# Hybrid encoder block: two weight blocks loaded into freed space, two bias loads and the query silus one step later, one low part moved

**Trace summary.** How to read it: one execution, slowest core, us unless ns; L and a number is a source line. 1 busy time by engine, 2 the same in 40 slices (tenths; PEclk the granted TensorE clock), 3 DMA queues, 4 the chain that set the end, 5 groups by cost and what they waited for, 6 DMA issues and landing times.

```text
span 469.6 us, 7375 instructions; the slowest of 8 cores (455.7 to 469.6 us)
## 1 busy us (share of the span) xinstructions
PE 434.4 (92%) x2784; PEld 377.4 (80%) x2784; DVE 346.0 (74%) x508; ACT 292.0 (62%) x493; POOL 37.7 (8%) x46
## 2 busy tenths in 40 slices
PE   2999999999999879999999979998889899999982
PEld 2979999999988769999999746787667688888862
DVE  4966747865888961538659867856898899999785
ACT  5914776557142662735438865667678788687695
POOL 0001205310000691000000000000000000000000
PEclk9998999999999985999999987999999999999998
DMA  7825165541121231064622999669699999999901
GB/s 236 290 68 157 25 112 112 96 63 45 47 89 46 91 136 47 1 225 123 213 91 73 292 347 344 243 210 282 225 279 354 342 334 315 337 335 330 314 7 45
DMA packets 27428, 85.97 MB, mean 183 GB/s; under 512 B 2656, under 2 KB 7040, under 8 KB 27392
## 3 DMA queue, kind: packets, MB, share of 16 engines
q1 hardware_dynamic: 21312, 76.43, 49.4%
q0 software_dynamic: 4736, 4.19, 5.7%
q10 hardware_dynamic: 1344, 4.87, 3.7%
HBM read 84.94 MB, written 0.54 MB: 182 GB/s over the span
## 4 chain that ended last, share of the span: by engine, by line
PE 56%; DVE 21%; ACT 9%; DMA 5%; issue 4%; DVEq 4%; ACTq 1%; SPq 0%
PE acc L1752 12%; PE acc L1556 8%; PE pair_b L1752 6%; DVE kvb L1200 5%; PE one L1593 4%; DMA raw<-blocks 4%; DVE w L641 3%; PE pair_a L1556 3%; PE acc L1542 3%; PE pair_a L1609 2%; DVE Y L1334 2%; DVE solved L1331 2%; ACT gcb L933 2%; PE acc L1550 2%; ACT L809 2%
## 5 line engine op out<-in xcount | busy, mean ns | idle before, releaser
L637 ACT ACTIVATE w<-raw 128x1024 fp32r<-128x1024 f32 x62 | 63.4, 1054 | 25.8 <-DMA raw<-blocks 22.1
L641 DVE TENSOR_TENSOR w<-raw,w 128x1024 fp32r<-128x1024 f32 x62 | 74.0, 1221 | 6.2 <-ACT w L637 6.1
L641 DVE TENSOR_TENSOR wl<-raw,wl 128x1024 fp32r<-128x1024 f32 x54 | 63.4, 1218 | 4.4 <-ACT wl L637 4.3
L1556 PE MATMUL acc<-h_new,w 128*128 128x320 f32 x328 | 58.6, 332 | 0.0
L1556 PEld LDWEIGHTS acc<-h_new,w 128*128 128x128 f32 x328 | 53.6, 205 | 0.1
L637 ACT ACTIVATE wl<-raw 128x1024 fp32r<-128x1024 f32 x54 | 53.3, 1053 | 0.1
L1752 PE MATMUL acc<-wl,hT 128*128 128x512 f32 x192 | 46.8, 393 | 1.3 <-DVE wl L641 1.2
L1752 PEld LDWEIGHTS acc<-wl,hT 128*128 128x128 f32 x192 | 35.5, 188 | 10.1 <-issue 1.8
L1200 DVE SCALAR_TENSOR_TENSOR kvb<-convin,params,kvb 128x1024 f32<-128x1024 f32 x24 | 31.1, 1294 | 3.3 <-ACT kvb L885 1.5
L1556 PE MATMUL pair_a<-h_new,w 128*128 128x320 f32 x184 | 29.3, 309 | 0.0
L809 ACT ACT_TABLE_LOAD x17 | 21.8, 1283 | 9.9 <-DVE kvb L1200 8.3
(11 more groups left out here) (306 smaller groups left out, 859.5 us busy)
## 6 DMA issues: line engine op xcount, KB each, us to landing
raw<-blocks SPq DMA_DIRECT2D x136, 512.0 KB, 11.8
x_sb<-x_t SPq DMA_DIRECT2D x8, 512.0 KB, 10.2
bias<-bias ACTq DMA_DIRECT2D x4, 640.0 KB, 7.4
gcb<-consts POOLq DMA_DIRECT2D x4, 512.0 KB, 5.2
gcb<-gc_rows POOLq DMA_DIRECT2D x4, 512.0 KB, 11.9
gain<-gains ACTq DMA_DIRECT2D x3, 512.0 KB, 9.2
x_res<-x_own ACTq DMA_DIRECT2D x1, 512.0 KB, 6.8
out<-out_sb SPq DMA_DIRECT2D x2, 256.0 KB, 2.2
```

Source lines behind the costliest of these rows:

```text
L637: nc.scalar.activation(w_part(n, 0), raw_block(n), ACT.Copy).then_inc(hi_made, 1)
L641: nc.vector.tensor_tensor(w_part(n, 1), raw_block(n), w_part(n, 0).bitcast(f32), ALU.subtract).then_inc(lo_made, 1)
L1556: last = mm(bank_of(j)[:, :job.width], w_part(n, a)[:, part * P:(part + 1) * P], h, start=(first and a + b == 0), stop=(end and a == 1))
```

**Timings so far.**

- median of 3 runs: 472.43 us (471.36 to 472.45)
- the profiled execution: 471.43 us
- its span, slowest core (core 6): 469.6 us
- spans of the eight cores: 455.7 to 469.6 us
- busy share of the span, core 6: PE 92%, PEld 80%, DVE 74%, ACT 62%, POOL 8%
- moved by DMA, core 6: 85.97 MB, 183 GB/s over the span
- ScalarE's wait for blocks ahead of L637, rows of w<-raw: 25.8 us of idle, 22.1 of it ended by a DMA

**Computes.**

```python
h = rmsnorm(x, g_mix)
proj = h @ w_in        # mixer A q|k|v, mixer B q|k|v (pre-conv), z, beta, decay, branch gates a|b
y_a = chunked_band_attention(q_a, k_a, v_a, rel_bias)   # 8 heads, band of 9 chunks of 64, bias
c = silu(causal_depthwise_conv(conv_in, conv_w))        # q_b, k_b, v_b of mixer B
o_b = gated_delta_rule(q_b, k_b, v_b, g, beta)          # chunks of 64, triangular solve, scan
y_b = rmsnorm(o_b, w_onorm) * silu(z)
merged = sigmoid(gate_a) * (y_a @ w_branch_a) + sigmoid(gate_b) * (y_b @ w_branch_b)
x = x + merged @ w_out
h = rmsnorm(x, g_ffn);  x = x + (silu(gate) * up) @ w_down      # d_ff 2816
x = x + sigmoid(rmsnorm(x, g_ple) @ w_ple_gate) * (p @ w_ple_proj)
return rmsnorm(x, g_final)
```

**Patch.**

- Blocks 24 and 25 (the first two of z) get raw slots of their own at 114 K and 118 K, where the inverse's levels (`Tc`, `Ns32`, `Ns64`) lay, used once; their load waits for the end of the inverse, `tt_final`. Blocks 26 to 34 take the nine slots that 24 to 32 had, and so on; in SP's order 27 now stands where 25 stood, 28 for 26, 26 for 24, followed by 24, 25 and 29.
- `cq`, which lay in that space, moves into the second conv buffer (100.5 K), with a drain of VectorE ahead of the copy into it.
- The stage `kq` on ScalarE waits for the low part of block 25, since `oq` lies where block 24 is loaded.
- The third bias load is put one step later (step 64), the fourth in step 66.
- ScalarE does the silu of a `conv_q` one step later; the silu of v's last feature thereby comes ahead of that of the first query feature, and `SILUS_OF_V` is 8 instead of 9.
- VectorE makes the low part of block 51 after `yT_lo` (and after `gated_b(1)`) instead of ahead of it.

```diff
-RAW_SLOT = [n % EARLY_RAW if n < N_WIDE else (n - N_WIDE + EARLY_RAW) % RAW for n in range(MORE_AT[0])]
-_in_turn = [(MORE_AT[0] - N_WIDE + EARLY_RAW + s) % RAW for s in range(RAW)]
-for _n in range(MORE_AT[0], N_BLOCKS):
+ONCE_AT = (N_WIDE, N_WIDE + 1)
+ONCE = RAW + len(MORE_AT)
+RAW_SLOT = [n % EARLY_RAW for n in range(N_WIDE)] + [ONCE + s for s in range(len(ONCE_AT))]
+_in_turn = [(EARLY_RAW + s) % RAW for s in range(RAW)]
+for _n in range(N_WIDE + len(ONCE_AT), N_BLOCKS):
...
-    for n, step in enumerate((c0 + 10, c0 + 16, last + 2, last + 2)):
+    for n, step in enumerate((c0 + 10, c0 + 16, last + 3, ATTENTION0 - 1)):
         put(step, "bias", n)
...
-    SILU_ORDER += [JOBS[j].feature for j in (ENDED[_step - 2] if _step > 1 else ()) if JOBS[j].kind == "conv_q"]
+    SILU_ORDER += [JOBS[j].feature for j in (ENDED[_step - 3] if _step > 2 else ()) if JOBS[j].kind == "conv_q"]
...
-        t = n - N_WIDE - 1
+        if n in ONCE_AT:
+            return LEVELS0 + 9
+        t = raw_slot(n) - EARLY_RAW - 1
...
-    first = N_WIDE + WIDE_RAW
+    first = N_WIDE + WIDE_RAW + len(ONCE_AT)
...
-        cq = at("cq", [P, Q_COLS], f32, 121 * K)
+        cq = at("cq", [P, Q_COLS], f32, 100.5 * K)
...
-        raw += [at(f"raw{RAW + s}", [P, 1024], f32, o * K) for s, o in enumerate((128, 132, 136, 8, 12, 124))]
+        raw += [at(f"raw{RAW + s}", [P, 1024], f32, o * K) for s, o in enumerate((128, 132, 136, 8, 12, 124, 114, 118))]
...
+                elif n in ONCE_AT:
+                    sp.wait_ge(tt_final, ROUNDS)
                 elif last is None:
 
-                    t = n - N_WIDE - 1
+                    t = raw_slot(n) - EARLY_RAW - 1
...
                     if name == "kq":
                         act.wait_ge(kq_ready, 1)
                         log_exp()
+                        lo_wait(act, ONCE_AT[-1])
                         square_sums(q_ps, oq, ssq)
...
-                for j in ended_before(step - 1) if step else ():
+                for j in ended_before(step - 2) if step > 1 else ():
                     if JOBS[j].kind == "conv_q":
                         silu(JOBS[j].feature)
...
                         dst = cq[:, :]
+                        dve.drain()
...
-            ahead.to(FIRST_LATE - 1)
+            ahead.to(FIRST_LATE - 2)
             dve.wait_ge(yT_hi, 2)
```

More of the change, by code:

```diff
@@ L596, in hybrid_block @@
         x_loaded = [sem(f"x_loaded{k}") for k in range(KT)]
-        raw_loaded = [sem(f"raw_loaded{s}") for s in range(RAW + len(MORE_AT))]
+        raw_loaded = [sem(f"raw_loaded{s}") for s in range(RAW + len(MORE_AT) + len(ONCE_AT))]
         mask_loaded = [sem(f"mask_loaded{s}") for s in range(2)]
```

**Estimate beforehand.** Late gate-weight DMA was taken to hold ScalarE's roundings, stopping TensorE and lowering its clock; core 7's 466.3 us less 5.45 (scores) and 1.05 (low part) gave 459.8, plus 1.83 and 1.0: 462.6 us, range 457.5 to 468.5.

**Outcome.** The kernel now needs 2.6% less time.

The changed kernel takes 460.81 us (median of 4 runs, 458.88 to 475.18) against 472.44 us before; the ratio is 0.9744, its 95% interval 0.9696 to 0.9792. Some runs, like that of 475.18 us, show a lower granted clock on cores of one die, which other runs of the same kernel do not; the medians hold such runs, the ratios leave them out. The forecast was 462.6 us. The profiled execution took 459.59 us for a span of 457.8 us, so 1.8 us lie around the span, as before.

A forecast was written before the change was run, and what follows sets the result against it.

The forecast's parts named there:

- likeliest case: Whole kernel: the summed forecast of 462.6 us, own range 459 to 466, chance 60%.
- Blocks earlier, bias later: Gate weights: blocks from 34 on land 3.0 us earlier; later bias loads free blocks 38 and 39 of 1.9 to 3.8 us.
- Either gain is enough: Gate blocks: a gain of 4.9 or 6.8 us, depending on the third bias load; either suffices to end ScalarE's stops.
- the clock falls all the same: Rival at the gates and scores: a slow core still loses TensorE's clock, costing 4.7 us; 467.3 us, chance 20%.
- 27.6 us for all cores: Attention, first to eighth score: every core takes core 2's 27.6 us, where core 6 took 34.6.
- The first score 0.75 us earlier: Ahead of the attention: z is emptied earlier, VectorE's wait shrinks, and the first score comes 0.75 us earlier.
- The silu: TensorE's first transposition of v: v's silu ends 1.8 us earlier on core 6, 0 on core 7, 0.5 on cores between.
- now the slowest: Core 7's span: 466.3 less 6.5 gives 459.8 us, the slowest core, with nothing gained from the silu.
- the early falls go too: Rival at the v wait: cores keep the clock without it and core 7 is luckier; 457.5 us, chance 12%.
- cq, the drains, kq's wait: Before the attention: four drains cost 0 to 0.8 us, 0.2 taken as hidden; kq's 0.5 us wait costs 0.
- The low part: After the scores: yT's low half comes 1.14 us earlier, TensorE gains 1.05 us, which passes to the end.
- The slower rival: Gates through attention: the clock falls and stays down for all eight heads, costing 13.8 us; 476.4 us, chance 3%.

The follow-up runs named there:

- e2: The changed kernel with the third and fourth bias loads back at their old steps; 464.19 us, ratio 0.9836 to the kernel before.
- e4: The kernel before with only the two bias loads issued later; 468.57 us, ratio 0.9921.
- e3: The kernel before with only the two z blocks in their own slots (cq moved, drains, wait at kq); 468.81 us, ratio 0.9849.
- e1: The changed kernel with z blocks 24 and 25 back in the old slots, cq and kq's wait as before; 461.94 us, ratio 0.9788.
- e5: The changed kernel with the query silus back at their old place; 462.45 us, ratio 0.9778.
- e10: The kernel before with only the query silus one step later; 472.21 us, ratio 0.9974.
- e6: The changed kernel with the low part of block 51 ahead of yT's low half again; 467.28 us, ratio 0.9806.
- e8: The changed kernel with five unused copies on ScalarE, each with a drain, ahead of emptying gate bank 1; 467.88 us, ratio 0.9884.
- e9: The changed kernel with VectorE's low parts of blocks 38 to 42 one place later; 458.43 us, ratio 0.9697.
- e11: The kernel before with only the low part of block 51 moved behind yT's low half; 472.05 us, ratio 0.9949.
- e7: The kernel before with 14 unused matmuls on TensorE between gate groups 2 and 3, where it stops; 469.72 us, ratio 0.9930.

**Why the prediction came out as it did.**

*The likeliest case came, and the time was 1.8 us too long.* 462.6 was forecast, 460.81 measured, inside the likeliest case's own range. The span was to be 459.8 us on core 7; it is 457.8 on core 3, so that it came this near is in part luck. The 1.8 us around the span held; the profiled execution lay 1.2 us below the median, for which 1.0 was taken.

*Blocks earlier, bias later: mechanism right.* SP issues blocks from 250.84 on, the roundings from 258 to 272 us have no wait for one, and TensorE's waits of 0.76 and 3.12 us are gone, as the prediction's list asked. The prediction called it a sign of being wrong if roundings still stopped for the DMA: four cores have such a wait (0.39 to 1.66 us, between 268 and 275 us), but TensorE stops for none of them. Two details missed. The fourth bias load is not issued behind the emptying of gate bank 1 but ahead of it (265.28 against 268.73): step 66 puts its stage ahead of the bank. And it takes its share: the 1.66 us ahead of 274.32 fall into its time; that they are its doing was not tried. Issues on core 3 from 255 to 276 us, KB each and median us from issue to landing:

```profile
bias<-bias ACTq DMA_DIRECT2D x2, 640.0 KB, 9.8
```

At 346 GB/s 655,360 bytes alone would be 1.9 us, an estimate; the two loads take 9.8 each, because blocks move beside them. That agrees with the round robin between queue rows which the Trainium skill (DMA: Bandwidth & Descriptors, Queues, rings and completion order) gives.

*Either gain is enough: right for the two parts together.* The prediction put their gain at 4.9 or 6.8 us and held either to be enough, and after has no stop for a gate bank on any core. What one part would do alone it did not say; there the expectations of e2 and e4, 28 to 29 us for the scores, missed on the cores that set the time. Without the bias move two cores of eight still lost 5.5 us (e2), with the slots alone two lost 2.2 and 2.3 (e3), with the bias move alone one lost 4.6 (e4). The rival "the clock falls all the same" described this, with its price of 4.7 us; it came in e2 to e4, and in after it did not, since there neither of the stops it needs was left. On core 5 too the 1.88 us of idle are one stop ahead of gate 3, no row of short ones. The Trainium skill (TensorE: Matmul & The Clock Gate, A second HAM failure mode: psum-queue depth-cycling) tells of a kernel whose TensorE idles briefly, but so often that its clock swings between the two levels. Cores 4 and 7 of e2 lost the clock behind one stop each, of 1.61 and 1.54 us, in a stretch otherwise busy; no run here shows the many short ones.

*27.6 us for all cores: right, 27.3 measured.* Core 2 of before was the right model of an undisturbed core.

*The first score 0.75 us earlier: right on core 6.* From the table load ahead of kq's new wait to the first score core 6 took 23.3 us and now takes 22.6: 0.7 us. But its value was taken for all cores. Core 7 gained 0.4, core 0 2.1, cores 1 and 2 nothing: z's late blocks had cost each core another amount, and the change took all of it. e1, where the slots are missing, has 22.6 to 23.8.

*The silu: the wait priced right, the clock behind it at nothing.* 1.8 us were forecast for a core at full clock; 1.2 (e5 against after) to 2.1 (before against e10) were measured where the clock was the same. But the sum priced this wait by its length alone, while it priced the stop at the gates with the clock that falls after it. On core 6 of before the clock fell here for 13.6 us, and its way from the inverse to the table load became 6.0 us shorter (94.3 to 88.4), though in after it was at the lower level from about 160 us, as it had not been before. Core 7's 0 cannot be read from the two executions, for its clock was not the same in them; on cores with the long early stretch (0.68) the way to the table load is 92.3 to 93.0 us with the move (e1, e2, e6, e8, e9) and was 92.8 on core 7 without it, which is no gain, as forecast.

*Core 7, 459.8, "now the slowest": the mis-sized term.* Its granted clock over 155 to 182 us, before, then after; then core 0 of e2, core 1 of e9:

```profile
155.00:182.00 27.00, 25.36 (x312) 22.81 (x310) 18.08 (x20) 16.58 (x32) 19.65 (x22) 0.68 0.28 96
```

```profile
155.00:182.00 27.00, 25.54 (x399) 23.23 (x398) 18.42 (x21) 18.70 (x37) 20.29 (x22) 0.87 0.34 107
```

```profile
155.00:182.00 27.00, 24.96 (x262) 22.48 (x261) 19.33 (x20) 15.75 (x30) 19.50 (x20) 0.63 0.33 99
```

```profile
155.00:182.00 27.00, 25.65 (x277) 22.91 (x276) 19.51 (x21) 15.99 (x31) 19.49 (x20) 0.68 0.29 99
```

The prediction left core 7 its 0.68, that is 0 us gained from the inverse to kq. In after's profiled execution it had 0.87 there, and the 92.8 us from the inverse to the table load became 88.3: 4.5 us on that core. Together with 0.4 up to the first score, 5.1 over the scores and 1.2 at the end, and 0.8 by which it reached the inverse earlier, that is its 12.0 us (466.3 - 454.3). 6.5 were forecast: 5.45 up to the last score, where 5.5 came, 1.05 at the end, where 1.2 came, and nothing ahead of them, where 5.3 came. Then core 3 is last: it reached the inverse at 157.4 us, later than any other core, and that was in no forecast. The rival "the early falls go too" (457.5 us) had two halves. Its first, that cores which lose the clock at the v wait keep it without that wait, is borne out: 16 of 25 cores against 0 of 19. Its second, a luckier core 7, came in this execution, but only by chance: core 0 of e2 (0.63, 96.4 us), core 7 of e6 (94.6) and core 1 of e9 (0.68, 94.3) have the change's silu and the long stretch from about 160 us all the same. That stretch the change is not shown to cure; in the profiled executions of the kernels with the silu move none to two cores have it, and the slowest core's time moves by some 4 us with it. Where it begins TensorE waits for ScalarE's `va_tok`: 1.2 to 2.1 us on every profiled core that fell there, but 0.2 to 1.9 us on those that did not. Why some cores fall there stays open.

*cq, the drains, kq's wait: hidden, as forecast.* On core 3 ScalarE's exponential for `rq` is out by 250.3 us and VectorE's scaling at 250.73 follows its own work without a gap. One thing was not forecast: with the slots but the old silu order, cores that are low only from about 160 us take 90.9 us to kq (e3, e5), against 90.0 to 90.1 in before and e4. Of these 0.8 us 0.5 are kq's own wait, made good by the first score; the other 0.3 stand ahead of the table load (89.1 against 88.7 to 88.8 us), and with the silu moved too they are gone (88.0 to 88.4 in after, 88.1 in e10). Through which instruction was not followed up.

*The low part: 1.05 us passes to the end.* Core by core it is 1.1 to 1.3 between e6 and after and 0.7 to 1.2 between before and e11.

*The slower rival,* the clock down through the whole attention, did not come; after's PEclk is 1.00 from 262 to 292 us on all cores. Even e8, with a stop as long as the one before, has it back by 280 us on core 6.

**What to carry to other kernels.**

A stop of TensorE in a dense stretch is to be priced twice, by its length and by the clock that may fall after it; here 1.5 to 1.6 us of idle cost up to 5.5. So is the wait at the v silu, which the sum took for 1.8 us and which on core 6 of before came with 13.6 us at the lower level. And a fix that leaves a short stop can lose most of its gain on the one core of eight that sets the time, and it is worth removing the last of it by a second, independent means. Where the time is a maximum over cores, read each stage on all cores, and don't subtract a stretch that looks like chance as if it would come again on the same core.

**What the runs showed of the hardware.**

- How near the edge a short stop is: of seven cores that stopped 1.50 to 1.61 us ahead of the gates (in e2, e3, e4 and e10, no filling), five lost the clock and two kept it; where the longest stop there was 1.4 us or less (before, e1, e2, e4) none did. The same stop can go either way.
- Matmuls that compute nothing useful hold the clock: e7's fourteen took 3.39 us and left the second to the eighth score at 23.4 or 23.5 us on seven cores, against 24.6 to 27.5 on the six cores of before that lost it.
- A wait one step long can decide a later stretch: the 19 cores that came to the v silu's wait (0.6 to 2.2 us) at the upper level all lost it, for 3.4 to 13.7 us; of 25 that came there without the wait 16 kept it.
